# RWKV-7 mixer of a hybrid layer: projection blocks two pairs ahead, key norm and features ahead of the state chain

## The chip, the cores and the metric

The kernel runs on one NeuronCore of a Trainium2 chip, as one program that does a whole inference step of two layers in float32. The metric is the device time of one execution in microseconds; the time of a kernel is the median of several executions.

## The reference, cut to what matters

A stream of 256 prompt frames and 32 frames of another, running stream goes through two layers. Layer 0 has a combined input projection for two mixers (gated linear attention, and RWKV-7 time mixing), an output projection and a dense SwiGLU; layer 1 has retention and a top-2-of-8 mixture of experts. The change touches the RWKV-7 mixer of layer 0 alone. Its input is `ub`, the last 1792 columns of the projection `u = h @ w_in`: 512 columns each for r, k and v and 256 for three low-rank gates.

```
ubs = ub + mu * (ub_prev - ub)                        # width-2 token shift
rb, kb, vb, wl, al, gl = split(ubs)
logw = -exp(-softplus(-(w0 + tanh(wl) @ w2)) - 0.5);  a = sigmoid(a0 + al @ a2);  g = sigmoid(gl) @ g2
kk = heads(kb * k_k);  kk = kk / max(sqrt(sum(kk * kk)), 1e-12)
kb = kb * (1 + (a - 1) * k_a)
for t:  S = S * exp(logw_t) + (S @ -kk_t) (kk_t * a_t)^T + v_t k_t^T;   y_t = S @ r_t      # 8 heads, S is 64 x 64
y = (groupnorm(y) + sum(r * k * r_k) * v) * g
```

## The kernel before

Activations lie with features on the partitions: `hT` is the normed input, 8 blocks of 128 features by 288 frames. A projection block of 128 output columns is eight accumulating products of a 128 x 128 weight tile with `hT[:, k, :]` (128 x 288), line 484. Its weights (0.5 MB) come through a ring of three slots: SyncE loads the blocks in the order r, k, v of each pair of heads, and a slot is loaded again as soon as its block has been used (`unit_used`).

The recurrence is done in chunks of 32 frames: 8 chunks of the prompt and one of the sample stream. The eight heads go in four pairs, one after another; the two heads of a pair share the 128 partitions. `GROUPS` are the frames in groups of 128, 128 and 32. Each engine runs its own list of instructions in order, written out by hand, and waits on semaphores; `t["name"].next(engine)` waits for the next event of that name, `.made(instruction)` makes one. The order for one pair is:

- front (`rw_front`): the start state and the four features (`rar`, `rbk`, `rsh`) are transposed by TensorE (lines 617, 621) and spread by VectorE and ScalarE (`rbx`, `rkx`, `rax`, `rvt`); plain key products (line 628), masked by VectorE into `rpw`.
- scores (line 640), masked by VectorE into `rsc`; `rq` is the identity plus a part of them. Between front and scores VectorE also does the normalisation of the pair before (lines 1557 to 1564), with a reciprocal.
- four levels of squaring and growing (lines 656, 658, 671), which invert a triangular matrix per chunk; ScalarE copies the squares to `rpw`, VectorE adds into `rq`.
- AKV (line 684), G and H (line 692), the bonus sum (line 698), M and N for every chunk (lines 703 to 707), which VectorE writes into `rmt` and `rnw`.
- the state chain: eight steps, each a 128 x 128 product of TensorE (line 724) and a VectorE instruction that makes the next state `rst` out of it (line 1539).
- y: nine chunks times two records of TensorE (line 728), transposed final states (line 731), the head mean (line 734), centring on VectorE, squares on ScalarE, the variance (line 610).

For the next pair, p + 1, the kernel does the following in the middle of pair p. TensorE computes its three projection blocks (`rw_block`): one after the first masked scores, one after the first squares, one after the first level. ScalarE copies them to `rx` and `rp`. VectorE does shift (`pro_shift`) after level 2, mix and squared keys (`pro_mix`) after level 3, `pro_key` after level 4. TensorE sums the squared keys (`rw_keys`, line 606) after G and H; ScalarE takes the root. VectorE then does `pro_inverse` (a maximum and a reciprocal, lines 1467 and 1468) after step 1 of the state chain, and `pro_kk` (four products, lines 1472 to 1475) after step 3.

The products of r, k and v of pair 0 come ahead of all that, on their own. After the last pair the output projection (`W_OUT`) follows.

Of the kernel before, what the change touches and what calls it, by code (L numbers as in the profile page):

```python
# [178 lines left out]
def program(nc, a, o):  # L179

    with ExitStack() as ctx:
# [284 lines left out]
        def _(pe):  # L466
# [132 lines left out]
            def rw_block(b):  # L599

                s = take()
                t["unit_used"].made(gemm(ps[:, b % 2, 0:T], s, 0, 128, hT))
# [9 lines left out]
            def rw_front(first):  # L612
# [10 lines left out]
                if not first:  # L623
                    rw_var()
                for h in range(2):
# [4 lines left out]
            def pair(more):  # L630
# [12 lines left out]
                t["rw_scored"].next(pe)  # L643
                if more:
                    rw_block(0)
                t["rw_scored"].next(pe, 2)
# [16 lines left out]
                if more:  # L663
                    rw_block(1)
                for level in range(1, 5):
# [10 lines left out]
                    if more and level == 1:  # L676
                        t["rw_evac"].next(pe)
                        rw_block(2)
                if more:
                    t["rw_evac"].next(pe, 2)  # L680
# [7 lines left out]
                t["rw_grown"].next(pe, 3)  # L688
                for g, (g0, n) in enumerate(GROUPS):
# [5 lines left out]
                if more:  # L695
                    rw_keys()
# [23 lines left out]
                t["rw_mns"].next(pe, 3)  # L720
                for c in (8, 1, 2, 3, 4, 5, 6, 7):
                    if c != 8:
                        t["rw_state"].next(pe, 2 if c == 2 else 1)
                    t["rw_step"].made(nc.tensor.matmul(ps[:, 2 if c == 8 else 0, 0:P], rmt[:, c, :], rst[:, c if c < 8 else 9, :], start=True, stop=True))  # L724
                t["rw_state"].next(pe)
# [3 lines left out]
                t["rw_ys"].made(ins)  # L729
                for s2, slot in enumerate((8, 10)):  # L730
                    ins = nc.tensor.transpose(ps[:, 2 + s2, 0:P], rst[:, slot, :], K("ident"))
                t["rw_final"].made(ins)
                t["rw_y"].next(pe)
                t["rw_mean"].made(nc.tensor.matmul(ps[:, 4, 0:T], K("heads"), rt[:, 0, :], start=True, stop=True))
                if more:
                    rw_front(False)
# [7 lines left out]
            rw_block(2)  # L744
            t["rw_evac"].next(pe, 2)
            rw_keys()
            rw_front(True)
            with pe.Fori(0, 3) as i:
                enter(i, RW_PER, 3)
                pair(True)  # L750
            leave(3, RW_PER)
            pair(False)
# [260 lines left out]
        def _(act):  # L1013
# [103 lines left out]
            def rw_block(b):  # L1117

                t["unit_used"].next(act)
                A(rx[:, b, :], ps[:, b % 2, 0:T], ACT.Copy)  # L1120
                t["rw_evac"].made(A(rp[:, b, 1:T], ps[:, b % 2, 0:T - 1], ACT.Copy))
# [21 lines left out]
            def pair(p, more):  # L1143
                if more:
                    rw_block(0)
                for level in range(1, 5):
# [7 lines left out]
                    if more and level < 3:  # L1154
                        rw_block(level)
# [6 lines left out]
                if more:  # L1162
# [7 lines left out]
                t["rw_ysq"].made(A(rt[:, 1, :], rt[:, 0, :], ACT.Square))  # L1170
                if more:
# [4 lines left out]
            for b in range(3):  # L1176
                rw_block(b)
            rw_root()
            rw_front(True)
            with act.Fori(0, 3) as i:  # L1180
                enter(i, RW_PER)
                pair(i, True)
            leave(3, RW_PER)
            pair(3, False)
# [127 lines left out]
        def _(dve):  # L1312
# [181 lines left out]
            def pair(p, more):  # L1494
# [18 lines left out]
                for level in range(1, 5):  # L1513
# [9 lines left out]
                    if more and level == 4:  # L1523
                        pro_key(p + 1)
# [328 lines left out]
```

How the kernel before makes its waits and increments, by code:

```python
    def wait(self, eng, d=0):  # L132
        eng.wait_ge(self.sem, self.value(d))
# [1 line left out]
    def next(self, eng, n=1):  # L135
        self.k += n
        eng.wait_ge(self.sem, self.value())
# [1 line left out]
    def link(self, eng, ins):  # L140
        self.made(ins)
        eng.wait_ge(self.sem, self.value())
# [208 lines left out]
        @block.sync  # L352
# [4 lines left out]
            def load(parts):  # L357
                sent, i, per = unit
                if sent >= RING or i is not None:
                    need = max(sent - RING + 1, 1)
                    sp.wait_ge(sem["unit_used"], need if i is None else i * per + need)
                slot = sent % RING
                for n, (dst, src) in enumerate(parts):
                    sp.dma_start(dst(slot), src).then_inc(arrived[slot], 16)
                unit[0] += 1
# [63 lines left out]
            head(lambda w: 0)  # L430
            with sp.Fori(0, 3) as i:
                unit[1:] = [i, 6]
                head(lambda w: i * w + w)
            unit[:] = [unit[0] + 12, None, 0]
            for half in range(2):
                for kh in range(2):
                    for j in (2 * half, 2 * half + 1):
                        load(columns(W_RETO, 256 * j, 256, KD * kh))
            sp.wait_ge(sem["slot_free"], RINGX)
            sp.wait_ge(sem["ret_stored"], 32 * 4)
            sp.wait_ge(sem["rounds_known"], 1)
            with sp.Fori(0, count_rounds(sp)) as r:
# [21 lines left out]
        @block.tensor  # L465
# [39 lines left out]
            pe.wait_ge(sem["in_ones"], 16)
            pe.wait_ge(sem["in_x"], 48)
# [256 lines left out]
            pe.wait_ge(sem["abo_added"], 8)
            norm()
```

## Time and profile before

| | us |
|---|---|
| median of 3 runs | 2003.76 (1999.17 to 2008.06) |
| the profiled execution, its own time | 2004.32 |
| its span, first to last instruction | 2002.8 |
| TensorE busy | 1836.0 |
| VectorE busy | 378.0 |
| ScalarE busy | 243.9 |
| GpSimd busy | 13.1 |

The profile comes from one execution. The granted clock of TensorE in it is 0.932 on the mean. The RWKV mixer lies between 167.9 us (pair 0's first projection block) and 478.1 us (first product of the output projection). In the rows, PE is TensorE's product and PEld its weight load, DVE is VectorE, ACT is ScalarE; a float32 product of TensorE shows as two records. VectorE's products and sums show the lines 1328 and 1331, those of its helpers `tt` and `stt`. A number in square brackets at the end of a timeline row is the time for which the engine was idle ahead of it, with what ended the wait; "issue" is a wait for nothing that the profile shows.

### The profile page before, as it was taken

To read this page: it belongs to the slowest core of one execution; us is meant where nothing else is said; L and a number is where in the kernel's file an instruction comes from. 1 tells how busy PE (TensorE), PEld (TensorE's weight loads), DVE (VectorE), ACT (ScalarE), POOL (GpSimd) and SP (SyncE) were. 2 spreads that over 40 slices of the span, in tenths; PEclk is the share of its full clock that TensorE was granted. 3 is DMA by queue.
4 is the path that set the end of the run, shared out by engine and by line. 5 is a ranking of instruction groups with operands and counts; after the bars stand their busy time and mean duration, and the time that the engine had idled before them with its cause. 6 is when DMAs were issued, how large, how long until landed. Compare 5 with 4: busy or idle time off the path is not lost.

```text
span 2002.8 us, 43354 instructions
## 1 busy us (share of the span) xinstructions
PE 1836.0 (92%) x19395; PEld 1407.9 (70%) x19395; DVE 378.0 (19%) x919; ACT 243.9 (12%) x510; POOL 13.1 (1%) x22
## 2 busy tenths in 40 slices
PE   6786887878899998999998989999999999999997
PEld 3565765666677776777776678595959595959682
DVE  1324545332100001121221121010101010101002
ACT  2412120110100000111121010101010100000001
POOL 0000000000000000000000000000000000000000
PEclk9887986877999998989997979999999999999998
DMA  4131110101344343333332159999999999998990
GB/s 130 32 79 47 33 32 0 63 1 53 105 132 141 105 136 126 126 116 116 115 119 70 63 207 407 400 359 342 366 344 358 349 348 357 339 363 334 369 327 25
DMA packets 223922, 377.15 MB, mean 188 GB/s; under 512 B 9136, under 2 KB 111063, under 8 KB 223640
## 3 DMA queue, kind: packets, MB, share of 16 engines
q1 hardware_dynamic: 218086, 364.21, 51.4%
q0 software_dynamic: 1984, 6.83, 0.9%
q10 hardware_dynamic: 3698, 3.68, 0.6%
q8 instruction: 143, 2.34, 0.4%
q14 instruction: 11, 0.09, 0.0%
HBM read 368.78 MB, written 5.91 MB: 187 GB/s over the span
## 4 chain that ended last, share of the span: by engine, by line
PE 89%; DVE 6%; ACT 2%; issue 2%; DMA 0%; DVEq 0%; SPq 0%; ACTq 0%
PE ps L484 29%; PE ps L966 24%; PE ps L985 11%; PE ps L791 4%; PE ps L937 2%; PE ps L930 2%; PE ps L503 1%; PE ps L728 1%; PE ps L671 1%; PE ps L724 1%; PE ps L656 1%; PE ps L658 1%; PE ps L870 1%; PE ps L866 1%; PE ps L587 1%
## 5 line engine op out<-in xcount | busy, mean ns | idle before, releaser
L484 PE MATMUL ps<-hT,ring 128*128 128x288 f32 x1888 | 486.7, 420 | 39.2 <-ACT gx L1094 10.9
L966 PEld LDWEIGHTS ps<-hx,xring 128*64 128x64 f32 x11264 | 468.9, 137 | 35.5 <-issue 35.0
L966 PE MATMUL ps<-hx,xring 128*64 128x96 f32 x11264 | 481.2, 247 | 12.2 <-issue 10.5
L484 PEld LDWEIGHTS ps<-hT,ring 128*128 128x128 f32 x1888 | 369.8, 197 | 147.3 <-issue 37.7
L985 PE MATMUL ps<-xring,gx_ 128*32 128x512 f32 x1584 | 228.2, 592 | 0.0
L987 PE MATMUL ps<-xring,gx_ 128*32 128x512 f32 x528 | 228.1, 592 | 0.0
L985 PEld LDWEIGHTS ps<-xring,gx_ 128*32 128x32 f32 x1584 | 64.3, 110 | 154.1 <-issue 153.2
L1328 DVE TENSOR_TENSOR gx_<-xsil,ps 128x384 f32<-128x384 f32 (+1 forms) x48 | 25.0, 521 | 437.6 <-PE ps L966 437.6
L791 PE MATMUL ps<-gT,ring 128*128 (+1 forms) x352 | 85.6, 406 | 0.7 <-DVE gT L1328 0.7
L791 PEld LDWEIGHTS ps<-gT,ring 128*128 128x128 f32 x352 | 66.8, 190 | 19.5 <-DVE gT L1328 1.1
L1284 ACT ACTIVATE xsil<-ps 128x384 f32<-128x384 f32 (+1 forms) x48 | 22.3, 465 | 458.5 <-PE ps L966 458.5
L1328 DVE TENSOR_TENSOR xT<-ps,xT 128x288 f32<-128x288 f32 x96 | 43.0, 456 | 169.0 <-PE ps L791 84.2
L484 PE MATMUL ps<-yR,ring 128*128 128x288 f32 x256 | 66.4, 423 | 6.8 <-DVE yR L1328 6.8
L484 PEld LDWEIGHTS ps<-yR,ring 128*128 128x128 f32 x256 | 50.8, 200 | 21.8 <-DVE yR L1328 7.3
L1328 DVE TENSOR_TENSOR yx<-ps,yq 96x512 f32<-96x512 f32 x8 | 5.5, 687 | 285.2 <-ACT yq L1293 285.2
L987 PEld LDWEIGHTS ps<-xring,gx_ 128*32 128x32 f32 x528 | 57.4, 110 | 0.0
L937 PE MATMUL ps<-giveT,yx 96*128 96x288 f32 x144 | 46.0, 441 | 3.3 <-DVE yx L1328 3.3
L930 PE MATMUL ps<-take_f,htok 128*64 128x96 f32 x864 | 40.7, 256 | 2.5 <-issue 2.5
L930 PEld LDWEIGHTS ps<-take_f,htok 128*64 128x64 f32 x864 | 38.6, 143 | 4.7 <-issue 4.2
L1328 DVE TENSOR_TENSOR gT<-fsil,ps 128x288 f32 (+1 forms) x22 | 10.0, 454 | 158.7 <-PE ps L484 158.7
L724 PE MATMUL ps<-rst,rmt 128*128 128x128 f32 x64 | 19.7, 412 | 20.2 <-DVE rst L1331 20.2
L484 PE MATMUL ps<-yT,ring 128*128 128x288 f32 x128 | 32.9, 421 | 3.9 <-DVE epsb L1577 3.9
(352 smaller groups left out, 1378.8 us busy)
## 6 DMA issues: line engine op xcount, KB each, us to landing
xring<-in_moe_w SPq DMA_DIRECT2D x264, 1024.0 KB, 7.1
ring<-in_ret_w_in SPq DMA_DIRECT2D x24, 1024.0 KB, 5.1
ring<-in_ffn_w SPq DMA_DIRECT2D x22, 1024.0 KB, 5.3
ring<-in_ab_w_in SPq DMA_DIRECT2D x24, 512.0 KB, 3.8
ring<-in_ffn_w SPq DMA_DIRECT2D x22, 512.0 KB, 3.5
ring<-in_ret_w_out SPq DMA_DIRECT2D x8, 1024.0 KB, 5.0
ring<-in_ab_w_out SPq DMA_DIRECT2D x4, 1024.0 KB, 5.1
out<-rS POOLq DMA_DIRECT2D x8, 512.0 KB, 3.6
```

The costliest lines, as they stand in the source:

```text
L484: ins = nc.tensor.matmul(out, w[:, k, c0:c0 + m], rhs[:, k, :], start=start and k == 0, stop=stop and k == ks - 1)
L503: ins = nc.tensor.matmul(ps[:, 7, 0:T], K("ones"), yT[:, k, :], start=k == 0, stop=k == KD - 1)
L587: ins = nc.tensor.matmul(ps[:, b, cc * C:(cc + 1) * C], gst[r, slot, :], gf[r, 2, cc * C:(cc + 1) * C], start=False, stop=c == n // C - 1, ...
L724: t["rw_step"].made(nc.tensor.matmul(ps[:, 2 if c == 8 else 0, 0:P], rmt[:, c, :], rst[:, c if c < 8 else 9, :], start=True, stop=True))
L791: ins = nc.tensor.matmul(ps[:, 4 - 4 * half + n, 0:T], w[:, x, n * P:(n + 1) * P], gT[:, k + x, :], start=first and x == 0, stop=last and ...
L930: ins = nc.tensor.matmul(ps[m:m + 64, 4 + k // 4, (k % 4) * CAP:(k % 4 + 1) * CAP], htok[:, g, k * P + m:k * P + m + 64], take_f[:, g, :], ...
L937: t["x_out"].made(nc.tensor.matmul(ps[:, 4 + k % 2, 0:T], yx[:, k * P:(k + 1) * P], giveT[:, :], start=True, stop=True))
L966: ins = nc.tensor.matmul(ps[m:m + 64, 2 * (j % 2) + x, c * CAP:(c + 1) * CAP], w[:, k, c * P + m:c * P + m + 64], hx[:, kh + k, :], start= ...
L985: ins = nc.tensor.matmul(ps[m:m + 32, 6 + c, :], gx_[:, 2 * j + x, m:m + 32], w[:, x, 512 * c:512 * c + 512], start=j == 0 and x == 0, sto ...
L987: ins = nc.tensor.matmul(ps[CAP:P, LENT[g], :], gx_[:, 2 * j + 1, 32 * g:32 * g + 32], w[:, 1, 0:512], start=j == 0, stop=j == 10)
L1284: t["x_silu"].made(A(xsil[:, j % 2, 0:n], ps[:, 2 * (j % 2), 0:n], ACT.Silu))
L1328: return v.tensor_tensor(out, x, y, op)
```

## The change

Three things are changed, all in the RWKV mixer.

- The projection blocks run two pairs ahead. Pair 0's and pair 1's are computed at the start. Pair p + 2's are computed in the second half of pair p: r and k in pieces of one product each between the steps of the state chain (PSUM banks 7 and 3), v after y in two parts, of five and three products, on both sides of the head mean (bank 1). They leave the place among scores, squares and level 1. The new argument `ahead` is true in pairs 0 and 1.
- The key sum goes ahead of G and H, and the root with it; the reciprocal and the last features (`pro_inverse`, `pro_kk`) go behind `pro_key`, ahead of M and N.
- The loop over pairs is two turns instead of three; pair 2 is written out.

The core of the diff:

```diff
@@ TensorE
+            def rw_piece(s, bank, ks):
+                w = ring[:, s, 0:KD * 128].rearrange("p (k n) -> p k n", k=KD)
+                for k in ks:
+                    ins = nc.tensor.matmul(ps[:, bank, 0:T], w[:, k, :], hT[:, k, :], start=k == 0, stop=k == KD - 1)
+                return ins
...
-            def rw_front(first):
+            def rw_front(first, ahead):
...
+                if ahead:
+                    t["rw_evac"].next(pe)
                 for h in range(2):                      # plain key products
...
-                t["rw_scored"].next(pe)
-                if more:
-                    rw_block(0)
-                t["rw_scored"].next(pe, 2)
+                t["rw_scored"].next(pe, 3)
...
-                if more:
-                    rw_block(1)                         # after the first squares
...
-                    if more and level == 1:
-                        t["rw_evac"].next(pe)
-                        rw_block(2)
-                if more:
-                    t["rw_evac"].next(pe, 2)
...
                 t["rw_x"].next(pe)
                 t["rw_grown"].next(pe, 3)
+                if more:
+                    rw_keys()
                 for g, (g0, n) in enumerate(GROUPS):    # G and H
...
                 t["rw_gh"].made(ins)
-                if more:
-                    rw_keys()
...
                 t["rw_mns"].next(pe, 3)
+                if more:
+                    t["rw_kroot"].next(pe)
+                if ahead:
+                    s7 = take()
+                    s3 = take()
                 for c in (8, 1, 2, 3, 4, 5, 6, 7):      # the state chain
...
                     t["rw_step"].made(nc.tensor.matmul(ps[:, 2 if c == 8 else 0, 0:P], rmt[:, c, :], rst[:, c if c < 8 else 9, :], start=True, stop=True))
+                    if ahead:
+                        k = c % 8
+                        ins = rw_piece(s7, 7, (k,))
+                        if k == 7:
+                            t["unit_used"].made(ins)
+                        ins = rw_piece(s3, 3, (k,))
+                        if k == 7:
+                            t["unit_used"].made(ins)
...
                 t["rw_ys"].made(ins)
+                if ahead:
+                    s1 = take()
+                    rw_piece(s1, 1, range(0, 5))
+                    t["rw_evac"].next(pe, 2)
                 for s2, slot in enumerate((8, 10)):     # final states
...
                 t["rw_mean"].made(nc.tensor.matmul(ps[:, 4, 0:T], K("heads"), rt[:, 0, :], start=True, stop=True))
+                if ahead:
+                    t["unit_used"].made(rw_piece(s1, 1, range(5, KD)))
...
             rw_block(0)
             rw_block(1)
             t["rw_evac"].next(pe)
-            rw_block(2)
+            rw_block(0)
             t["rw_evac"].next(pe, 2)
             rw_keys()
-            rw_front(True)
-            with pe.Fori(0, 3) as i:
+            rw_block(2)
+            rw_block(4)
+            t["rw_evac"].next(pe)
+            rw_block(2)
+            rw_front(True, False)
+            t["rw_evac"].next(pe, 2)
+            t["rw_kroot"].next(pe)
+            with pe.Fori(0, 2) as i:
                 enter(i, RW_PER, 3)
-                pair(True)
-            leave(3, RW_PER)
-            pair(False)
+                pair(True, True)
+            leave(2, RW_PER)
+            pair(True, False)
+            pair(False, False)
@@ ScalarE
                 t["rw_x"].made(A(rax[0:TS, 2, :, 1, :], ps[0:TS, 0, 256:384].rearrange("p (h v) -> p h v", h=2), ACT.Copy))
+                if more:
+                    rw_root()
                 t["rw_gh"].next(act)
...
-                if more:
-                    rw_root()
                 t["rw_yi"].next(act)
                 t["rw_yis"].made(A(ryi[:, :], ps[:, 6, 0:T], ACT.Copy))
+                if ahead:
+                    rw_block(0, 7)
+                    rw_block(1, 3)
...
                 t["rw_ysq"].made(A(rt[:, 1, :], rt[:, 0, :], ACT.Square))
+                if ahead:
+                    rw_block(2, 1)
...
             for b in range(3):
-                rw_block(b)
+                rw_block(b, b % 2)
             rw_root()
+            for b in range(3):
+                rw_block(b, 2 + 2 * (b % 2))
             rw_front(True)
@@ VectorE
                     if more and level == 4:
                         pro_key(p + 1)
+                        pro_inverse()
+                        pro_kk(p + 1)
...
-                    if more and c == 1:
-                        pro_inverse()
-                    if more and c == 3:
-                        pro_kk(p + 1)
```

## Rows read from the trace of the kernel before

**Rows 1.** The page, part 1: busy time, share of the span, instructions.
```profile
PE 1836.0 (92%) x19395; PEld 1407.9 (70%) x19395; DVE 378.0 (19%) x919; ACT 243.9 (12%) x510; POOL 13.1 (1%) x22
```
**Rows 2.** Windows by stage: stretch, length, busy by engine, PEclk, DMA share, GB/s.
```profile
198.28:241.29 43.01, 40.89 (x354) 34.28 (x352) 20.13 (x69) 9.41 (x35) 0.00 (x0) 0.96 0.14 38
241.29:252.98 11.69, 4.87 (x21) 3.15 (x17) 7.24 (x16) 0.41 (x1) 0.00 (x0) 0.69 0.00 0
252.98:264.97 11.99, 10.98 (x49) 8.81 (x49) 4.07 (x10) 2.70 (x11) 0.00 (x0) 0.59 0.00 1
264.97:313.51 48.54, 41.51 (x354) 34.38 (x352) 23.70 (x74) 9.41 (x35) 0.00 (x0) 0.93 0.12 32
313.51:325.51 12.00, 5.18 (x21) 3.35 (x17) 7.25 (x16) 0.41 (x1) 0.00 (x0) 0.67 0.00 0
325.51:339.02 13.51, 12.50 (x49) 9.71 (x50) 4.07 (x10) 2.70 (x11) 0.00 (x0) 0.50 0.00 0
339.02:391.93 52.91, 48.22 (x355) 38.93 (x353) 23.70 (x74) 9.53 (x35) 0.00 (x0) 0.78 0.17 59
...
417.41:456.82 39.41, 30.72 (x304) 26.41 (x302) 17.81 (x54) 6.98 (x28) 0.00 (x0) 0.84 0.01 1
456.82:465.01 8.19, 4.53 (x21) 2.90 (x17) 3.44 (x10) 0.41 (x1) 0.00 (x0) 0.75 0.00 0
```
**Rows 3.** Timeline of the state chain: start, us, engine, line, what [idle before].
```profile
245.35 0.49 PE L724 MATMUL ps<-rst,rmt 128*128 128x128 f32 x2 [2.30 <-DVE rst L1331]
...
458.95 0.49 PE L724 MATMUL ps<-rst,rmt 128*128 128x128 f32 x2 [0.44 <-DVE rst L1331]
```
**Rows 4.** Timeline of the start of the mixer.
```profile
167.88 13.31 PE L484 MATMUL ps<-hT,ring 128*128 128x288 f32 x48 [4.59 <-DVE yT L1328]
...
186.26 1.30 PE L606 MATMUL ps<-rt,const 128*128 128x288 f32 x2 [5.07 <-DVE rt L1328]
...
192.54 0.47 PE L617 MATMUL ps<-const,rsi 128*128 128x128 f32 x1 [4.98 <-DVE rsi L1480]
```
**Rows 5.** Timeline, first projection block within pairs 0 and 1.
```profile
202.20 4.15 PE L484 MATMUL ps<-hT,ring 128*128 128x288 f32 x16
...
272.34 6.22 PE L484 MATMUL ps<-hT,ring 128*128 128x288 f32 x16 [4.92 <-DVE rsc L1328]
```
**Rows 6.** Timeline ahead of the first squares, pair 0 and the last pair.
```profile
203.92 0.88 DVE L1328 TENSOR_TENSOR rq<-rsc,const 128x256 f32<-128x256 f32 x3
...
427.23 0.77 PE L656 MATMUL ps<-rpw,rsc 128*128 128x128 f32 x2 [5.30 <-DVE rq L1328]
```
**Rows 7.** Windows from level 3 to level 4, pair 0 and the last pair.
```profile
223.43:226.63 3.20, 2.42 (x24) 2.21 (x25) 2.90 (x12) 1.07 (x6) 0.00 (x0) 1.00 0.02 5
439.37:442.13 2.76, 2.41 (x24) 2.18 (x24) 1.06 (x3) 1.07 (x6) 0.00 (x0) 1.00 0.00 0
```
**Rows 8.** Timeline of VectorE, first write of M and N, pair 0.
```profile
236.12 0.42 DVE L1328 TENSOR_TENSOR rmt<-ps,const 64x256 f32<-64x256 f32 x1 [4.14 <-PE ps L707]
```
**Rows 9.** Windows that show the granted clock (PEclk, third from the end).
```profile
267.00:272.00 5.00, 0.42 (x9) 0.26 (x8) 4.02 (x9) 0.00 (x0) 0.00 (x0) 0.77 0.00 0
374.70:384.10 9.40, 8.78 (x41) 6.07 (x39) 3.42 (x10) 1.79 (x5) 0.00 (x0) 0.55 0.00 0
430.00:456.80 26.80, 23.41 (x267) 20.32 (x266) 8.08 (x25) 6.33 (x26) 0.00 (x0) 1.00 0.00 1
```
**Rows 10.** Timeline of y and mean, a like product at 1.00, next front.
```profile
147.90 1.07 PE L587 MATMUL ps<-gf,gst 64*128 64x32 f32 x8
...
252.98 4.02 PE L728 MATMUL ps<-rz,rst 128*128 128x32 f32 x18 [1.01 <-DVE rz L1328]
257.54 1.33 PE L734 MATMUL ps<-rt,const 128*128 128x288 f32 x2
...
332.35 0.45 PE L617 MATMUL ps<-const,rsi 128*128 128x128 f32 x1 [0.94 <-DVE rsi L1480]
```
**Rows 11.** Timeline of weight loads, first M product after the bonus.
```profile
233.32 0.19 PEld L703 LDWEIGHTS ps<-rbx,rgh 128*64 128x64 f32 x2 [0.39 <-issue]
```

More of the change, by code:

```diff
@@ L596, in _, with rw_block @@
             leave(2, GLA_PER)
-            def rw_block(b):
+            def rw_block(bank):
                 s = take()
-                t["unit_used"].made(gemm(ps[:, b % 2, 0:T], s, 0, 128, hT))
+                t["unit_used"].made(gemm(ps[:, bank, 0:T], s, 0, 128, hT))
+            def rw_piece(s, bank, ks):
[3 more added lines that the diff above has]
+                return ins
             def rw_keys():
@@ L629, in rw_front, with pair @@
                 t["rw_plain"].made(ins)
-            def pair(more):
+            def pair(more, ahead):
                 t["rw_state_put"].next(pe)
@@ L734, in pair @@
                 t["rw_mean"].made(nc.tensor.matmul(ps[:, 4, 0:T], K("heads"), rt[:, 0, :], start=True, stop=True))
+                if ahead:
+                    t["unit_used"].made(rw_piece(s1, 1, range(5, KD)))
                 if more:
-                    rw_front(False)
+                    rw_front(False, ahead)
                 else:
@@ L1114, in _, with rw_block @@
             leave(2, GLA_PER)
-            def rw_block(b):
+            def rw_block(b, bank):
                 t["unit_used"].next(act)
-                A(rx[:, b, :], ps[:, b % 2, 0:T], ACT.Copy)
-                t["rw_evac"].made(A(rp[:, b, 1:T], ps[:, b % 2, 0:T - 1], ACT.Copy))
+                A(rx[:, b, :], ps[:, bank, 0:T], ACT.Copy)
+                t["rw_evac"].made(A(rp[:, b, 1:T], ps[:, bank, 0:T - 1], ACT.Copy))
             def rw_root():
@@ L1141, in rw_front, with pair @@
                     t["rw_tok"].made(A(rvt[0:n, g, :], ps[0:n, 5 + g, 3 * P:4 * P], ACT.Copy))
-            def pair(p, more):
-                if more:
-                    rw_block(0)
+            def pair(p, more, ahead):
                 for level in range(1, 5):
@@ L1153, in pair @@
                         t["rw_power"].made(ins)
-                    if more and level < 3:
-                        rw_block(level)
                 t["rw_akv"].next(act)
@@ L1161, in pair @@
                 t["rw_ghs"].made(A(rgh[0:TS, 2, :, :], ps[0:TS, 0, 0:256].rearrange("p (h v) -> p h v", h=2), ACT.Copy))
-                if more:
-                    rw_root()
                 t["rw_yi"].next(act)
                 t["rw_yis"].made(A(ryi[:, :], ps[:, 6, 0:T], ACT.Copy))
+                if ahead:
+                    rw_block(0, 7)
+                    rw_block(1, 3)
                 t["rw_final"].next(act)
@@ L1176, in _ @@
             for b in range(3):
-                rw_block(b)
+                rw_block(b, b % 2)
             rw_root()
+            for b in range(3):
+                rw_block(b, 2 + 2 * (b % 2))
             rw_front(True)
-            with act.Fori(0, 3) as i:
+            with act.Fori(0, 2) as i:
                 enter(i, RW_PER)
-                pair(i, True)
-            leave(3, RW_PER)
-            pair(3, False)
+                pair(i, True, True)
+            leave(2, RW_PER)
+            pair(2, True, False)
+            pair(3, False, False)
             t["shifts_turned"].next(act)
@@ L1571, in _ @@
             rw_front(0)
-            with dve.Fori(0, 3) as i:
+            with dve.Fori(0, 2) as i:
                 enter(i, RW_PER)
                 pair(i, True)
-            leave(3, RW_PER)
+            leave(2, RW_PER)
+            pair(2, True)
             pair(3, False)
```

## The prediction

> **What bounds the kernel now.** I read four views in this order. The page first: TensorE is busy for 92% of the span [rows 1], so a change counts only where TensorE waits, or where it works at the lower of its two clocks (the granted clock 1.00 in the rows is 2.4 GHz, 0.50 is 1.2 GHz). Then the windows cut at the steps of the RWKV mixer [rows 2]. The mixer runs from about 181 to 478 us of a span of 2002.8 us, four pairs of heads after one another, and nothing outside it is touched. I cut each pair in three: A, from its first score matmul to the first step of the state chain; C, the eight steps; Y, from the first y matmul to the next pair's scores. The reader is to see two things. A takes 43.0, 48.5 and 52.9 us in the pairs that carry the next pair's three projection blocks, and 39.4 us in the last one, which carries none. C takes 11.7 and 12.0 us with TensorE busy for 5 of them (pair 2's is pair 1's again), and 8.2 in the last pair. Then the timeline of C [rows 3]: a step waits 2.30 us for VectorE's state, because VectorE is in the reciprocal of the key norm; in the last pair, without it, a step is a wait of 0.44 and a product of 0.49, 0.93 in all. Y is at 0.50 nearly throughout [rows 2]: C, with TensorE mostly idle, lets the clock fall, and the pair pays for it afterwards. Last the start [rows 4].
>
> The sum is made against the profiled execution, 2004.32 us (span 2002.8), which stands 0.56 above the median 2003.76.
>
> **Part 1, pair 1's blocks go to the start.** Now TensorE starts pair 0's blocks at 167.88 us and ends them at 181.2, waits until 186.26 for VectorE's mix, does the key sum (1.30) and waits again until 192.54 for the features [rows 4]. New blocks follow the key sum, at 187.6, in place of the second wait. Bounds: all at the high clock 3 x 3.87 = 11.6 us (a block's 16 records last 4.15 [rows 5], some 3.87 where the next product follows without a drain), all at the low one 23.2. I take 13.3, as pair 0's three blocks took, after a wait of the same kind [rows 4]. End 200.9. The front of pair 0 (nine us later than its features) then runs beside nothing but at the high clock: 12 transposes and six products, half of the 5.7 us from 192.54 to 198.28, plus issue: 3.5. Scores at 204.4 instead of 198.28: **+6.1** (bounds +4.4 to +18).
>
> **Part 2, A without blocks.** The last pair is the model: its first squares start at 427.23 [rows 6], its chain at 456.82, so 29.6 us, and 9.8 from scores to squares, which VectorE sets (masks, y norm of the pair before, score masks). Three things are added to it in pairs 0 to 2. The shift and mix of the next pair stay on VectorE between the levels; the level that they delay lasts 3.20 us in pair 0 and 2.76 in the last pair [rows 7]: +0.4. The key sum moves ahead of the two G/H products, where TensorE has no wait to put it in. It is one product of 288 columns: 0.48 at the high clock, 1.30 with its drain at the low one [rows 4]; bounds 0, if TensorE waits there anyway, and 1.3. I take +0.7, nearer to the high clock, at which A runs there; ScalarE's root behind it lies beside those products. The reciprocal and the four feature products move to VectorE between the last level and the M/N products. Their size is the VectorE busy time of C in a pair with them less that of the last pair, 7.25 - 3.44 = 3.8 [rows 2], some 4.3 with the waits of one on the other; the room is 4.14 us in which VectorE waits for M/N [rows 8], plus 0.7 by which these are later. I take 0; with no room it would be 4.3 per pair. So A is 39.4 + 1.1 = 40.5 in pairs 1 and 2, against 48.5 and 52.9: **-8.0 and -12.4**. (2.1 of the 8.0 is the first block, which ran 6.22 us instead of 4.15 after TensorE had waited 4.92 for the score masks [rows 5].) Pair 0 has no y norm of an earlier pair ahead of its score masks; now VectorE ends what the squares need at 204.8, 6.5 after the scores, with these at the low clock [rows 6]; at the high one their first group comes 0.9 sooner: 5.6 from scores to squares, and 5.6 + 29.6 + 1.1 = 36.3 in all, against 43.0: **-6.7**.
>
> A rule speaks against this part. What the rows show: without blocks, in the last pair, the clock is 1.00 from 430 to 456.8 with TensorE busy for 23.4 of 26.8 us; it fell in 267 to 272, after scores, with TensorE busy for 0.42 of 5 us; and it was at 0.55 from 374.7 to 384.1 although TensorE was busy for 8.8 of 9.4 [rows 9]. The Trainium skill, "TensorE: Matmul & The Clock Gate", section "HAM oscillation — how this bites in real kernels", says that an engine which waits between short bursts drops to half clock and starts each burst cold. By that rule the levels, which are short bursts between waits, would run at 1.2 GHz once the blocks no longer fill them; the last pair's row speaks against it, the row of 374.7 leaves it open. By the rule the sum would be R2's below, by the last pair's row the one I make.
>
> **Part 3, C with pieces between the steps (pairs 0 and 1).** Each step is followed by two products of 288 columns, one eighth of a block each: 0.48. A step's own product occupies TensorE for 0.22 (two 128-column records). 0.22 + 0.97 = 1.19 per step; the next step can start 0.93 after the last [rows 3], so it waits for TensorE, not for VectorE. 8 x 1.19 = 9.5, and 0.2 until VectorE's rz: 9.7, against 11.7 and 12.0: **-2.0 and -2.3**. Bounds: below, 8 x 0.93 = 7.4, if all of it hides; above, everything at 1.2 GHz, 8 x (0.43 + 1.94) = 18.9. I take the high clock, since TensorE is then full here, as in A. Weights: their loads start when the earlier pair's blocks have been used, tens of us before, so no step waits for a DMA. Queued behind a late step would be every piece, y and the transposed states; ScalarE's busy time in A is 2.4 higher with three blocks than without [rows 2], 0.8 a block; two are copied while y runs (2.3), so the wait ahead of the final transposes is free.
>
> **Part 4, C of pair 2.** No pieces and no reciprocal: it becomes the last pair's 8.2, against 12.0 [rows 2]: **-3.8**.
>
> **Part 5, Y (pairs 0 and 1).** At the low clock the y products take 4.02 us and the mean starts 4.56 after their start, once VectorE has added y [rows 10]. At the high one eight records of the same 32 columns take 1.07 [rows 10], so 18 take 2.3. Then five pieces (2.4) cover VectorE's add, and 0.2 for the final transposes: the mean at 4.9. From the mean to the next front are 2.3 us now, a wait for the centring [rows 10]; mean and three pieces (0.5 + 1.5) fill it. From there to the scores are 13.51 - 4.56 - 2.27 = 6.7 us of products at the low clock; half of it, and 0.6 for issue, is 4.0. Together 10.9, against 12.0 and 13.5: **-1.1 and -2.6**. At the low clock it would be 13.5 plus those of the eight pieces (7.8) that no wait covers, some 19. Y of pair 2 is as before.
>
> **Sum.** +6.1 - 6.7 - 8.0 - 12.4 - 2.0 - 2.3 - 3.8 - 1.1 - 2.6 = -32.8. 2004.32 - 32.8 - 0.56 = **1971.0 us**. Loads of the output projection start earlier and find nothing that waits for them; POOL's stores wait for the last pair and move with it.
>
> **The rivals.**
> R1, TensorE stays at 1.2 GHz through C and Y of pairs 0 and 1: C +9.2 and Y +8.4 in each, +35.2 together, so 2006 us, no change. For it: C and Y are at 0.50 to 0.69 now [rows 2]. Against: that follows C with TensorE busy for 5 of 12 us, which the pieces end.
> R2, the slower side: the levels of pairs 0 to 2 fall to 1.2 GHz. Price: pair 2's A has the work of pair 1's and took 4.4 us more [rows 2], with 9.4 us at 0.55 in it, so what takes 5.0 became 9.4, a factor of 1.9. On the 23.4 us of products in the last pair's stretch [rows 9] that is 21 per pair: one pair 1992, two pairs 2013, three pairs 2034. It is slower by more than 0.5% (10 us) once 43 us are lost, that is when all three pairs are hit. The Trainium skill's rule quoted above would give this. Against it stands the last pair.
> R3, the pieces don't hide: each switch between a step and a piece costs the 0.39 us of issue that stands before the 64-column products [rows 11]. 24 switches x 0.39 x 2 pairs = 18.7, so 1990. Against: the gap stands where the tile shape changes, and steps and pieces are all 128*128; a block's eight products follow one another without it.
> R4, the features don't fit ahead of M/N and the change only moves the stall: 3 x 4.3 = 12.9, so 1984. For it: the room is only some 0.5 us larger than the work.
>
> **Chances.** Forecast 0.71, its own range 1963 to 1979 (one cold stretch as in pair 2 more or less, 4 us, and as much for the start). R1 0.06, half of it partial (about 1990). R2 0.08: one pair 0.02, two 0.02, three 0.04. R3 0.08, R4 0.05, a better time than 1963 0.02. Less than 0.5% either way can't be told from no change here. Faster: forecast, R3, R4, the better time, the partial R1 and R2 in one pair, 0.91; same: full R1 and R2 in two pairs, 0.05; slower: R2 in three, 0.04. The range, 1962 to 1987, holds the forecast and R4 and stops short of R3 and the no-change side, some 2 in 10.
>
> **What the profile would show.** Right: three blocks from 187.6 to about 201; A without 288-column block products, near 40 us, the clock low only for the gap after the scores and some 3 us behind it; the reciprocal (L1468) ahead of the first rmt write, with no idle of TensorE before the chain; C near 9.7 with pieces between steps and a period near 1.2; clock 1.00 through C and Y of pairs 0 and 1; Y near 11. Wrong: a step period over 1.5, or C and Y at 0.50 (R1, R3); levels at 0.50 (R2); rmt written late (R4); a wait for ring weights at the pieces; any change outside the mixer.

## The result, and the profile after

The changed kernel takes 1957.1 us (median of 4 runs, 1954.1 to 1958.4) against 2002.8 for the kernel before: a ratio of 0.9762, with an interval of 0.9736 to 0.9788. It saves 45.7 us where 32.8 were forecast, and lies 5 us below the range's low end. The profiled execution took 1957.19 us (span 1955.6, granted clock 0.952 on the mean).

The page, part 1, answers to [rows 1]. TensorE lost 36 us of busy time with the same 19395 instructions, so much of the gain is clock, not work.

```profile
PE 1799.7 (92%) x19395; PEld 1386.8 (71%) x19395; DVE 377.2 (19%) x919; ACT 244.1 (12%) x510; POOL 13.0 (1%) x22
```

Windows of the mixer by stage, columns as in [rows 2]: A, C and Y of pair 0, A of pair 1, A, C and Y of pair 2, A and C of pair 3. Pair 1's C and Y are pair 0's.

```profile
205.21:243.73 38.52, 31.63 (x306) 27.50 (x304) 24.26 (x78) 8.23 (x33) 0.00 (x0) 0.87 0.01 4
243.73:253.58 9.85, 9.82 (x51) 7.82 (x49) 3.54 (x10) 0.89 (x3) 0.00 (x0) 1.00 0.00 0
253.58:263.88 10.30, 10.30 (x66) 8.50 (x66) 4.07 (x10) 3.84 (x14) 0.00 (x0) 1.00 0.59 154
263.88:304.91 41.03, 29.44 (x307) 25.62 (x305) 27.61 (x80) 7.90 (x32) 0.00 (x0) 0.92 0.00 0
...
325.06:365.31 40.25, 29.66 (x307) 25.78 (x305) 27.12 (x80) 7.92 (x32) 0.00 (x0) 0.92 0.02 8
365.31:373.22 7.91, 4.25 (x19) 2.73 (x17) 3.44 (x10) 0.41 (x1) 0.00 (x0) 0.79 0.00 0
373.22:385.39 12.17, 11.16 (x49) 8.82 (x49) 4.07 (x10) 2.71 (x11) 0.00 (x0) 0.58 0.01 2
385.39:429.73 44.34, 34.24 (x305) 29.69 (x303) 17.80 (x54) 7.01 (x28) 0.00 (x0) 0.77 0.00 1
429.73:437.62 7.89, 4.22 (x20) 2.71 (x17) 3.44 (x10) 0.41 (x1) 0.00 (x0) 0.82 0.00 0
```

The reader is to see C and Y of pairs 0 and 1 at 1.00 with TensorE full, and A near 40 but for the last pair.

The timeline answers to [rows 3, 4 and 8]: pair 1's blocks run without a gap up to the front; a step (L728) follows the last after 1.19 us, and the pieces (L608) leave no wait; in VectorE's rows the features end at 238.0, and it still waits 0.53 us for the M product.

```profile
187.43 1.30 PE L613 MATMUL ps<-rt,const 128*128 128x288 f32 x2 [5.07 <-DVE rt L1357]
188.52 13.72 PE L484 MATMUL ps<-hT,ring 128*128 128x288 f32 x48
202.07 0.27 PE L624 MATMUL ps<-const,rsi 128*128 128x128 f32 x1
...
245.03 0.38 PE L728 MATMUL ps<-rst,rmt 128*128 128x128 f32 x2
245.25 1.14 PE L608 MATMUL ps<-hT,ring 128*128 128x288 f32 x4
246.22 0.38 PE L728 MATMUL ps<-rst,rmt 128*128 128x128 f32 x2
```

```profile
237.57 0.46 DVE L1357 TENSOR_TENSOR rbk<-rt,rexp 128x288 f32<-128x288 f32 x1
238.56 0.42 DVE L1357 TENSOR_TENSOR rmt<-ps,const 64x256 f32<-64x256 f32 x1 [0.53 <-PE ps L706]
```

Each term, forecast and measured, as differences of the two traces in us:

| term | forecast | measured |
|---|---|---|
| start (first block to first score) | +6.1 | +5.7 |
| A of pairs 0, 1, 2, 3 | -6.7, -8.0, -12.4, 0 | -4.5, -7.5, -12.7, +4.9 |
| C of pairs 0, 1, 2, 3 | -2.0, -2.3, -3.8, 0 | -1.8, -2.2, -4.1, -0.3 |
| Y of pairs 0, 1, 2, 3 | -1.1, -2.6, 0, 0 | -1.7, -3.2, -1.3, 0 |
| the mixer together | -32.8 | -28.6 (310.2 to 281.65) |
| ahead of the mixer | 0 | +1.2 |
| behind it | 0 | -19.8 |

The last line is the miss. Below are the windows behind the mixer, of before and then of after: output projection and norm; FFN up; FFN down and norm; retention; router; experts to the end. No instruction differs there.

```profile
478.11:522.84 44.73, 39.52 (x154) 30.25 (x155) 8.78 (x18) 4.00 (x4) 1.23 (x2) 0.96 0.31 100
522.84:691.98 169.14, 168.47 (x696) 131.68 (x694) 10.35 (x23) 9.04 (x22) 0.00 (x0) 1.00 0.40 124
691.98:789.65 97.67, 91.44 (x369) 70.84 (x369) 5.73 (x12) 4.00 (x4) 0.00 (x0) 0.98 0.42 140
789.65:1152.34 362.69, 350.36 (x1432) 267.30 (x1432) 68.94 (x107) 53.96 (x83) 8.73 (x12) 0.94 0.31 102
1152.34:1176.30 23.96, 19.53 (x94) 16.01 (x95) 12.21 (x74) 5.54 (x8) 0.00 (x0) 0.60 0.03 5
1176.30:2002.80 826.50, 798.27 (x14456) 608.55 (x14456) 83.34 (x188) 66.51 (x121) 0.00 (x0) 0.99 0.92 339
849.90:863.60 13.70, 13.70 (x42) 11.01 (x42) 0.00 (x0) 1.13 (x1) 2.18 (x3) 0.50 0.32 116
849.92:858.83 8.91, 8.91 (x32) 7.51 (x32) 0.00 (x0) 0.00 (x0) 1.45 (x2) 0.50 0.32 120
```

```profile
450.72:495.13 44.41, 39.20 (x148) 29.75 (x148) 7.86 (x16) 4.00 (x4) 1.22 (x2) 0.92 0.32 101
495.13:668.16 173.03, 172.36 (x702) 134.39 (x701) 11.28 (x26) 9.04 (x22) 0.00 (x0) 0.99 0.39 121
668.16:764.14 95.98, 89.75 (x368) 69.78 (x369) 5.72 (x12) 4.00 (x4) 0.00 (x0) 1.00 0.43 142
764.14:1111.86 347.72, 335.38 (x1433) 256.27 (x1433) 68.97 (x107) 53.97 (x83) 8.71 (x12) 0.99 0.32 106
1111.86:1135.80 23.94, 19.77 (x94) 15.95 (x95) 12.20 (x74) 5.54 (x8) 0.00 (x0) 0.62 0.03 5
1135.80:1955.60 819.80, 795.16 (x14456) 606.97 (x14456) 82.72 (x188) 66.51 (x121) 0.00 (x0) 0.99 0.92 341
821.58:826.47 4.89, 4.89 (x33) 4.25 (x32) 0.00 (x0) 0.00 (x0) 1.45 (x2) 1.00 0.57 214
```

Retention gives 15.0 of the 19.8 us, and its clock is 0.94 before and 0.99 after. The last row of each fence is the same string of products in the first head, of 32 to 256 columns: it takes 8.91 us at 0.50 before and 4.89 at 1.00 after. The row ahead of it in the first fence shows the whole stretch: before, the clock is at 0.50 from 850 to 863.6 with TensorE busy for all 13.70 us. Before has a second such stretch in the fourth head (1054.8 to 1068.5). It has two more that come with waits of TensorE of 3.0 and 3.2 us: in the norm behind the down projection (781.7 to 785.2) and at the start of retention (788.6 to 795.4). After has one of this kind, at the start of FFN up (492.7 to 499.6). From the output projection to the router the stages take 698.2 us before and 685.1 after, -13.1; the experts' stage gives the other 6.7.

### The profile page after: what moved, and what is told of

Same layout as the page of the kernel before. It is cut to its first block, busy times and chain, and to the rows that moved or that the text cites. A ratio compares the mean times of both kernels' runs of the same rounds, so it can differ in the third digit from the quotient of the medians.

```text
span 1955.6 us, 43238 instructions
## 1 busy us (share of the span) xinstructions
PE 1799.7 (92%) x19395; PEld 1386.8 (71%) x19395; DVE 377.2 (19%) x919; ACT 244.1 (12%) x510; POOL 13.0 (1%) x22
## 4 chain that ended last, share of the span: by engine, by line
PE 90%; DVE 5%; ACT 3%; issue 1%; DMA 0%; DVEq 0%; SPq 0%; ACTq 0%
PE ps L484 28%; PE ps L991 24%; PE ps L1010 11%; PE ps L816 4%; PE ps L962 2%; PE ps L955 2%; PE ps L608 1%; PE ps L503 1%; PE ps L675 1%; PE ps L662 1%; PE ps L664 1%; DVE rsc L1357 1%; PE ps L587 1%; PE ps L740 1%; PE ps L728 1%
## 5 line engine op out<-in xcount | busy, mean ns | idle before, releaser
L484 PE MATMUL ps<-hT,ring 128*128 128x288 f32 x1792 | 455.0, 416 | 31.5 <-ACT gx L1119 10.9
L484 PEld LDWEIGHTS ps<-hT,ring 128*128 128x128 f32 x1792 | 348.4, 195 | 132.8 <-issue 29.6
L662 PE MATMUL ps<-rpw,rsc 128*128 128x128 f32 (+1 forms) x48 | 12.6, 368 | 25.1 <-DVE rq L1357 25.1
```

Of the source, the lines that this page charges most:

```text
L484: ins = nc.tensor.matmul(out, w[:, k, c0:c0 + m], rhs[:, k, :], start=start and k == 0, stop=stop and k == ks - 1)
L662: ins = nc.tensor.matmul(ps[0:n, 2 + g, 256 * h:256 * h + n], turned, plain, start=True, stop=True)
```

## The experiments

**1. Copies.** Before and after once more, unchanged.

> The kernel before, unchanged, as a second sample of where TensorE's clock falls outside the mixer. In the trace of before it is low with TensorE busy at 850 to 863.7 us (end of the first retention head) and at 1054.8 to 1068.5 (fourth head), and in the down projection at 780 to 795; the changed kernel has none of these. Theory P (the low stretches are set by where a piece of the program lies in time): the same stretches again, retention's first head 90.1 us, down projection and its norm 104.6, median 2003. Theory X (they fall by chance in each execution): other stretches, heads between 83.6 and 90, median between 1985 and 2008. Theory D (the change reaches later stages directly): same as P here.

> The changed kernel unchanged, as a second sample. Place: the clock rises 4.4 to 4.6 us after the output projection starts, retention 347.7, no low stretch in the down projection. Experts' stage: 819.8 again if it goes with the program, otherwise 812 to 827. Whole time 1954 to 1960.

Measured: the copy of before 1998.25 us (ratio 0.9999, 0.9982 to 1.0016), 698.3 us from output projection to router, experts 826.65; the low stretches begin at 781.2, 849.5 and 1054.3. The copy of after: 1954.15 us, 685.1, experts 817.1. So the stretches belong to the program and are no accident of one execution (a_half and b_half of experiment 5 show each pattern a third time): theory X falls. The mixer of before varies: 306.5 us in its copy, mainly because the stretch of pair 2's AKV [rows 9] is missing there. It is 306.5 in b_half too, and in b_pad1 and b_pad2 less their fills, so the trace that the prediction was made from, with 310.2, is the longest of five. After's mixer repeats (281.55 in its copy).

**2. Fills between the mixer and the output projection.** TensorE waits for them.

```diff
+            for _ in range(25):                              # a_pad25; 2 in a_pad2 and b_pad2
+                link(v.memset(rnw[:, :, :], 0.0))
             t["mixed"].made(v.memset(epsb[:, 4:5], 0.0))
```

> The changed kernel with 25 fills of a dead tile on VectorE between the mixer and the first add of the output projection, some 26 to 28 us in which TensorE waits, so that every later stage lies about where it lay in the kernel before. Theory P: the low stretches of before come back in the later stages (some 18 us), so 1957 + 27 + 18 = 2002. Theory D: the later stages stay as in the changed kernel, 1957 + 27 = 1984. Theory X: between them, and another trace of it would differ; later stages' lengths do not follow their place.

> The kernel before with two such fills, 2 to 2.3 us. Theory P: the later stages move by 2 us, some of the low stretches go or others come: 1985 to 2010, retention's first head no longer 90.1. Theory D: 2003 + 2.2 = 2005, stages as in before. Theory X: anything between 1987 and 2010, without relation to the copy's trace.

> The changed kernel with two such fills, 2 to 2.3 us. Theory P: some low stretches come into the later stages, 1959 to 1977. Theory D: 1957 + 2.2 = 1959, stages as in the changed kernel. Theory X: 1957 to 1975.

A fill took 1.02 us and 0.31 of wait, so 25 of them 33 us, more than I had reckoned. Measured: a_pad25 1995.5 us, 5 above after plus its fills, with a low stretch in the third head (986.5 to 1000.1, retention 354.4). b_pad2 1989.9, *faster* than before by half a percent (ratio 0.9948, 0.9932 to 0.9963) although work was added: retention 347.7, as after (row below). a_pad2 1958.5. Theory D falls: before, merely moved by 2.65 us, has after's retention. Theory P holds, but not by position as such: a_pad25 starts its output projection at 482.7, near before's 478.1, and has another pattern.

```profile
792.86:1140.53 347.67, 335.34 (x1433) 256.25 (x1433) 68.97 (x107) 53.96 (x83) 8.71 (x12) 0.99 0.32 106
```

The traces show what goes with it. The output projection starts at the low clock and speeds up some us later, and the time from its start to that rise sorts the kernels; why it does is not shown. The last us of the low clock in before, after and a_pad1 (below):

```profile
478.11:481.30 3.19, 3.19 (x7) 2.33 (x8) 0.00 (x0) 0.00 (x0) 1.23 (x2) 0.50 0.22 84
```

```profile
450.72:455.10 4.38, 4.38 (x9) 3.20 (x10) 0.00 (x0) 0.00 (x0) 1.22 (x2) 0.50 0.19 65
```

```profile
453.60:456.80 3.20, 3.20 (x7) 2.34 (x8) 0.00 (x0) 0.00 (x0) 0.03 (x1) 0.50 0.14 48
```

| start to rise, us | output projection to router, us | kernels |
|---|---|---|
| 3.26 to 3.37 | 698.2 to 698.3 | before, b_copy, a_norm, a_pad1, b_half |
| 4.1 to 5.2 | 684.8 to 685.9 | after, a_copy, a_pad2, b_pad2, keys_only, blocks_only, a_whole, an_pad2, an_fill, an_fill_copy, a_half |
| 5.5 to 5.6 | 692.4 to 692.5 | a_pad25, b_pad1 |

This was made a test: one shorter fill (`rnw[:, 0:8, :]`) should move after into the first line, and before out of it.

> The changed kernel with one shorter fill (128 x 1024, some 1.2 us) between mixer and output projection. In ten traces the output projection starts at the low clock, and the clock rises 3.25, 3.36 and 3.32 us after its start in the three kernels whose later stages hold low stretches with TensorE busy at about 303 and 576 us after that start (before, its copy, a_norm), and 4.1 to 5.5 us after it in the seven that have none of these. Theory P, made sharper: that offset alone decides. This fill moves it from 4.48 to some 3.26: the low stretches of before come back in the down projection and in retention's first and fourth heads, and 1.2 us of waiting cost some 18 to 20: 1975 to 1979, with the rise 3.3 us after the start. Without such a rule: 1957 + 1.2 = 1958.

> The kernel before with the same 1.2 us fill. Theory P: the offset leaves 3.25 and the low stretches of before go from the later stages: from 2000 to some 1986 (14 to 16 us, as with two fills, which gave 1989.9), although work was added. Without such a rule: 2000 + 1.2 = 2001.

Measured: a_pad1 1967.5 us (ratio 0.9837, 0.9821 to 0.9854): 1.2 us of waiting cost 10.4, or 13.3 against the copy of after. The granted clock was 0.944 to 0.945 in all four executions, and 0.949 to 0.954 in the eight of after and its copy. In the trace the clock rises 3.27 us after the start, and the low stretches begin 303.6, 371.9 and 576.7 us after it, as in before (303.6, 371.9, 576.7):

```profile
667.47:765.14 97.67, 91.44 (x368) 70.84 (x369) 5.72 (x12) 4.00 (x4) 0.00 (x0) 0.98 0.41 140
765.14:1127.84 362.70, 350.37 (x1432) 267.26 (x1432) 68.93 (x107) 53.90 (x83) 8.71 (x12) 0.94 0.31 101
1151.80:1970.80 819.00, 794.72 (x14456) 607.20 (x14456) 82.69 (x188) 66.44 (x121) 0.00 (x0) 0.99 0.92 342
825.60:839.10 13.50, 13.50 (x40) 10.81 (x41) 0.00 (x0) 1.13 (x1) 2.17 (x3) 0.50 0.33 117
```

That is 13.1 us more than in after for the stages up to the router, the same as in before; the 18 to 20 expected had the experts' 6.7 in them, which did not come. b_pad1: 1995.3 us, 5 less than before by the medians where 14 to 16 were expected, and a ratio of 0.9986 (0.9966 to 1.0005), which is not clear of no change; its offset of 5.6 us is in the third line, which I did not know yet.

Within one line the whole time changes by about the 32.8 us forecast: before against a_pad1 less its fill, both of the first line, 2000.4 - 1966.3 = 34; b_pad2 against a_pad2, both of the second, 31.4. That is in part chance: in these traces the mixer gives 28.7 and 25.0, and the experts' stage, whose cause is open, 7.5 and 10.2.

**3. The parts of the change.** keys_only is before with the key sum, root and features moved; blocks_only is after with these moved back; a_whole is after with r and k whole behind y:

```diff
-                    if ahead:                                # pieces between the steps
-                        ins = rw_piece(s7, 7, (k,))
...
                 if ahead:                                    # behind y
+                    t["unit_used"].made(rw_piece(s7, 7, range(KD)))
+                    t["unit_used"].made(rw_piece(s3, 3, range(KD)))
                     s1 = take()
```

> The kernel before with one part of the change alone: key sum and root ahead of G and H, reciprocal and last features ahead of M and N; the blocks stay among scores, squares and level 1. By the prediction's terms the mixer (first projection block to first product of the output projection, 310.2 us before) loses 3.5, 3.8 and 3.8 us in the chains of pairs 0 to 2 (to some 8.2 each) and gains 0.7 of key sum in each: 301. If the features do not fit ahead of M and N (rival R4), A grows by up to 4.3 a pair instead: 310 or more. The whole time is the mixer's change plus what the later stages gain or lose by their new place, which the padded kernels put at 0 to 16 us: 1978 to 1996 if place decides there; 1990 to 1994 if the later stages stay as in before.

> The changed kernel with key sum, root, reciprocal and features back at their old places, blocks two pairs ahead as changed. By the prediction's terms: A 0.7 shorter in pairs 0 to 2; the chain of pair 2 back at some 12; the chains of pairs 0 and 1 some 12 too, since the 2.3 us wait for the reciprocal is now partly covered by pieces: mixer 281.65 - 2.1 + 4.1 + 4.3 = 288. If the pieces cover that wait wholly, 284. Whole time 1957 + 2 to 6, give or take the later stages' place.

> The changed kernel with r and k not in pieces between the steps of the chain but whole, behind y. If the pieces fill TensorE's waits in the chain, as the prediction has it: the chains of pairs 0 and 1 fall from 9.85 to some 7.9 us (as pair 2's), their last steps and y at the low clock, and Y grows from 10.3 by 7.7 us of blocks at the high clock or 15.5 at the low one, and by 2 for y: mixer 281.65 + 2 x (8 to 16) = 297 to 313. If interleaving gains nothing (rival R3): Y grows by no more than the pieces' share of C, mixer 282 to 286.

Windows of pair 0 of keys_only (AKV to chain, C) and of blocks_only (C), then C and Y of a_whole:

```profile
233.53:247.45 13.92, 12.28 (x151) 10.16 (x148) 11.31 (x29) 1.79 (x5) 0.00 (x0) 1.00 0.00 1
247.45:256.23 8.78, 4.56 (x20) 2.94 (x17) 3.52 (x10) 0.41 (x1) 0.00 (x0) 0.73 0.00 0
```

```profile
241.93:253.98 12.05, 10.35 (x52) 7.65 (x49) 7.27 (x16) 0.90 (x3) 0.00 (x0) 1.00 0.00 0
```

```profile
245.64:254.73 9.09, 4.88 (x19) 3.15 (x17) 3.51 (x10) 0.41 (x1) 0.00 (x0) 0.68 0.00 0
254.73:276.60 21.87, 21.87 (x98) 17.66 (x98) 4.07 (x10) 4.43 (x15) 0.00 (x0) 0.82 0.26 73
```

keys_only: 1983.5 us (0.9913, 0.9889 to 0.9936). The key sum costs 0.56 ahead of the chain (13.36 in before), 0.7 forecast, and the features nothing; C falls to 8.78, 0.6 more than the 8.2 forecast. The mixer is 305.6, not 301: a longer low stretch behind the gap of pair 3 and one behind its AKV add 5.4 to A there. Its whole time owes more to its place: it stands in the second line, with 685.1 us up to the router, 13.1 less than before. blocks_only: 1964.0 us, mixer 291.9 (288 expected), C of pairs 0 and 1 12.05, as before with blocks in it: TensorE is full there for 10.35 of 12.05, and the reciprocal still sets the step. So pieces and features each take away what limits the other. a_whole: 1975.7 us, mixer 302.1: C 0.8 shorter, Y 11.6 longer, 10.8 a pair for not interleaving. R3 falls.

**4. VectorE's order after scores.** In after, TensorE waits 7.7, 7.4, 6.9 us (pairs 1 to 3) between scores and squares. a_norm puts the score masks ahead of the y norm:

```diff
                 if more:
                     rw_front(p + 1)
+                    rw_masks(p + 1)                          # score masks, rq, bonus: were first in pair(p + 1)
                 t["rw_root"].next(dve)                       # y norm of pair p
```

> The changed kernel with one move on VectorE: the score masks of the next pair go ahead of the normalisation of y (reciprocal and four more instructions, 4.7 us), which then lies in the 4.72 us for which VectorE waits for level 1's first product. If the gap between scores and squares (TensorE idle 7.7, 7.4 and 6.9 us in pairs 1 to 3, 3.2 in pair 0, which has no earlier y) is VectorE's order of work, A falls by 4.5 to 5 us in pairs 1 to 3, to some 36, mixer 281.65 - 14.5 = 267, whole time about 1943 and the later stages' place. If the gap is the masks alone or the low clock, nothing changes: 1955 to 1960.

> The kernel a_norm (score masks ahead of the y norm) with two fills, 2.4 to 2.7 us. a_norm has the changed kernel's mixer less 16 us, and the low stretches of before in its later stages: 1952.4. Theory P: the fills take it out of that place; 1952.4 + 2.5 - 10 to 14 = 1941 to 1945. Without such a rule: 1955.

The gap of pair 1 in a_norm and its A:

```profile
270.01 0.46 PE L662 MATMUL ps<-rpw,rsc 128*128 128x128 f32 x2 [3.07 <-DVE rq L1357]
```

```profile
264.49:301.95 37.46, 30.63 (x306) 26.78 (x304) 27.72 (x80) 7.93 (x32) 0.00 (x0) 0.91 0.00 0
```

The mixer went from 281.65 to 265.45 us, where 267 was expected (A of pairs 1 to 3 lost 3.6, 6.1 and 8.2, not 4.5 to 5 each), but the whole time only to 1952.4: its output projection starts 3.32 us ahead of the rise, and the 13 us come back. With two fills (an_pad2) it takes 1941.1 (0.9712, 0.9694 to 0.9730), the best of all kernels here: 2.65 us of waiting bought 11.3.

an_fill adds to a_norm products that nobody reads where pairs 2 and 3 have no pieces.

```diff
                     if ahead:
                         ins = rw_piece(s7, 7, (k,))
...
+                    else:
+                        rw_fill(7, 1)                        # one product of 288 columns after each step
```

> The kernel a_norm with products whose result nobody reads where pairs 2 and 3 have no pieces: one of 288 columns after each step of the chain, five after y and three after the mean. Theory: chain and Y of pairs 2 and 3 are at the low clock since TensorE is mostly idle there, as in the kernel before; with TensorE filled they go as in pairs 0 and 1: chain 8.2 to 7.9 (0.71 of a step's 0.93 us), Y of pair 2 13.5 to 10.3, Y of pair 3 13.1 to some 11: mixer 265.45 to some 260. If the low clock there has another cause, they stay and the added products lengthen them: 266 to 272. The whole time depends on the place: 1935 to 1955.

> The kernel an_fill unchanged, as a second sample: mixer 260.7 again. Its experts' stage was 826.6, the longest of the kernels with the changed mixer. If that stage's length is chance of an execution or of a chip: 813 to 820 and a whole time of 1932 to 1940; if it goes with the program, 826 and 1946 again.

C and Y of pair 2 in an_fill:

```profile
356.59:364.35 7.76, 7.33 (x36) 4.28 (x33) 3.53 (x10) 0.41 (x1) 0.00 (x0) 1.00 0.00 0
364.35:374.65 10.30, 10.30 (x66) 8.50 (x66) 4.07 (x10) 2.41 (x9) 0.00 (x0) 1.00 0.01 2
```

C fell from 8.23 to 7.76 and Y from 13.52 to 10.30, mixer 260.7: filled, both stay at 1.00. Unlike the fills of VectorE these products add no wait. The whole, 1945.8 us (copy 1944.1), is above an_pad2 all the same, because its experts' stage is 826.6 and 824.1 against 815.9.

**5. The experts' stage.** It takes 812.6 to 826.7 us in these traces with the same products. a_half and b_half leave out half of every load of the last expert matrix (and so a part of the result); a_code32 and a_code64 put 32 or 64 products of 8 columns behind the wait for the routing.

```diff
+                            dst = dst[:, 0:1, :]             # a_half, b_half
...
             t["picked"].next(pe)
+            for _ in range(32):                              # a_code32
+                nc.tensor.matmul(ps[:, 7, 48:56], K("ident"), K("ident")[:, 0:8], start=True, stop=True)
```

> The changed kernel without half of the loads of the experts' last weight matrix (11 of 33 loads per expert fetch 0.5 MB instead of 1 MB; the products run on what lies in the ring, so that part of the mixture is left out in effect). The stage of the experts, from the first gather to the end, is 812.6 to 826.7 us in fourteen traces with the same work, 819.8 in the changed kernel and 826.5 in before. Theory L (those differences are waits for weights): with a sixth less to load the waits go and the stage is equal in both kernels, 805 to 812. Theory K (they come from elsewhere): it stays 6 to 7 us shorter than in the same edit of before.

> The kernel before with the same loads left out. Theory L: experts' stage within 1 us of the one above, 805 to 812, and the difference of the two kernels' whole times is then mixer and clock alone: 28 and 13, so 38 to 43. Theory K: 812 to 820, whole difference 45 to 48.

> The changed kernel with 32 products of 8 columns, read by nobody, in TensorE's list behind the wait for the routing, ahead of the experts; about 5 us of their own. In the traces the experts' stage goes with TensorE's list: 812.6 to 819.8 us for the nine samples with the list of the changed kernel in its length, 820.2 to 826.7 for before and its variants, 826.6 and 824.1 for an_fill, which is a_norm (812.6) with 32 products more. Theory K2 (the place of the experts' code in TensorE's list sets the stage): with 32 more it is 822 to 827, as in an_fill. Theory C (it differs by chip, load or execution): 812 to 820.

> The same with 64 products, about 10 us of their own. Theory K2: another length than with 32 and than without, up or down by several us, and reproduced within 3 us in no other list. Theory C: 812 to 820 again, as without them.

Measured: experts 812.3 (whole 1952.3 us) and 820.0 (1996.3): they lose 7.5 and 6.5 us, and a difference of 7.7 stays, so theory L is not borne out. Waits without a named releaser, in the products of the experts' first matrices, are 3.3 us in a_half and 8.5 in b_half. With all loads they are 3.8 us in a_norm (812.6), 8.8 in after, 10.5 in before and 14.2 in an_fill (826.6): the stage is long where they are long, but they are only a part of it. a_code32 (1983.5 us) and a_code64 (1984.2): 822.5 and 822.9. The first fits K2, the second, equal to it, does not; both ran on a chip on which before took 2003.9 us, and the trace of a_code32 is of its fastest execution, 8.6 us below its median. The added products took 13.7 and 27.3 us, not the 5 and 10 expected. Ahead of them both kernels belong to the second line of experiment 2: the clock rises 4.5 us after the output projection's start, and the router starts 661.1 us after it, as in after. What sets this stage's length stays open: it repeats within 3 us in copies and is shorter in all samples of the changed mixer but four (an_fill, its copy, and these two).

## Why the prediction was wrong

**The step that failed** is the sentence of its first paragraph that "nothing outside it is touched", taken in the sum as a cost of nothing: unchanged code behind the mixer took 19.8 us less. 13.1 of them are TensorE's clock: retention 15.0 less, the down projection and its norm 1.7 less, output projection and FFN up 3.6 more. Strings of products in two retention heads, and products behind two waits, ran at 1.2 GHz before and at 2.4 after, and experiment 2 shows that a shift by 1.2 us decides it: a_pad1 gives them back; 2.65 us take them from before in b_pad2. The change had moved the output projection's start from 3.26 to 4.48 us ahead of the rise, which nothing in the argument aimed at: that gain is luck. The prediction's own sign of being wrong, "any change outside the mixer", came; it gave a better time than 1963 a chance of 0.02. The prediction had such a row before it, the stretch at 0.55 with TensorE busy for 8.8 of 9.4 us [rows 9], and used it as a risk inside the mixer only. 6.7 are the experts' stage, cause open.

**The mixer's terms** were right in kind, together 4.2 us too large against the trace that they were made from. Against the 306.5 us of the other four traces of before the mixer gains 24.9, and the forecast is 7.9 too large: A of pair 2 takes 49.1 us there and not 52.9, so that -12.7 for -12.4 is luck in part, and A of pair 3 takes 41.6 and not 39.4. Two were mis-sized. A of pair 0, -4.5 for -6.7: the clock falls in the score gap there too, for 10.1 us instead of the few allowed (6.8 in the copy of after, where A is 37.6). A of pair 3, +4.9 for 0: the low stretch behind its gap ends later, and a second one comes behind AKV. Both are low stretches with TensorE mostly busy, of pair 0 and pair 3:

```profile
209.50:219.60 10.10, 8.29 (x42) 7.96 (x43) 2.67 (x11) 2.20 (x8) 0.00 (x0) 0.50 0.00 0
417.70:424.40 6.70, 6.23 (x40) 4.79 (x41) 0.00 (x0) 0.42 (x2) 0.00 (x0) 0.50 0.01 2
```

Start, A of pairs 1 and 2, C and Y came within 0.7 us each, but for Y of pair 2 (-1.3, forecast unchanged).

**The rivals.** R1 is out: C and Y of pairs 0 and 1 are at 1.00, and an_fill shows that filling TensorE is what keeps them there. R2 came in a small part: the first levels of pair 0 lie in its low stretch above, those of pair 3 in one from 390.4 to 404.0 us. As a whole it is out: the levels hold 1.00 without blocks, in pair 1 from 277.8 to 304.8 with TensorE busy for 23.1 of 27.0 us. The prediction treated all waits between bursts alike; there the clock held over waits of up to 0.94 us, and in each pair it fell in the wait of 3.2 to 7.7 us behind the scores.

```profile
277.80:304.80 27.00, 23.10 (x264) 20.08 (x264) 17.88 (x51) 6.74 (x27) 0.00 (x0) 1.00 0.00 0
```

R3 is out by a_whole. R4 is out, by little: the room forecast was 0.5 us larger than the work, and 0.53 us of wait are left.

## What to carry to other kernels

A change that shortens one stage also moves every later one against the rises and falls of TensorE's clock, and that alone was worth 13 us either way here: compare stages, not only totals, and try a gain again with a wait of 1 to 3 us behind it before believing a total or dropping a change (a_norm looked like 5 us and is 16). Where unchanged code shows a low clock with TensorE busy, a forecast needs bounds for it. Work put into the waits of a chain of small steps hides if the chain's other limit goes at the same time: neither part alone shortened C to what both give with the blocks in it.

## What the runs showed of the hardware

TensorE's clock fell at 850.0 us of before with TensorE busy for all of the 7.0 us ahead and all of the 13.7 us that it stayed low, in a string of products of 32 to 256 columns and the block behind it, and the same string ran at the high clock in after: waiting is not the only thing that went with a lower clock here.

```profile
843.00:850.00 7.00, 7.00 (x23) 3.35 (x22) 1.28 (x1) 1.44 (x2) 0.00 (x0) 1.00 0.45 150
```

The Trainium skill, "TensorE: Matmul & The Clock Gate", section "What's actually happening", says that the chip's measure of activity runs freely beside the kernel, so that the same kernel begins with more or fewer slow products depending on where it falls, at less than 1% of a typical span. The traces agree in size, 13.1 us are 0.7% of this span, and in that a shift alone changes how many products are slow. They differ in place: here it was paid hundreds of us behind the start, and the same way in each copy of a program. The measure itself shows in no row.
